# The samples' second-layer mixer put with the second prompt tile, and side stages weighted by time

### Which function is being tuned?

```python
q, k, v = odd_project(x, pos, w_in)              # 1024 x 3072
o = merge_by_denominator(stats)                  # three dilation groups, 16 heads
y = o.reshape(B, T, ODD_MIX) @ w_out             # 1024 x 1024
x = layer_norm(ALPHA * x + y, g, b)
q = (x @ peer_w_q)                               # 1024 x 2048
# scores against sub_keys, top 16 of each half, top 16 of the pairs: eidx, gate
a = gelu(einsum('nhkd,nd->nhk', u[eidx], x))
y = einsum('nhk,nhkd->nd', gate * a, v[eidx])
```

### What does the change do?

All three of the samples' second-layer matmuls, input, output and queries, are done on the weight pieces of tile 1; their attention follows tile 1's attention. The windows merge, the side stages get weights in microseconds, and the steps summed by VectorE are listed apart from the windows.

```diff
--- before.py
+++ after.py
@@ -1081,7 +1081,7 @@
     row_landed, variance, rooted, gathered, normed = [
         k.sem(name, n) for n in ("rows_landed", "variance", "rooted", "quarters_out", "tile_normed")]
     stage = Stage(k, 2 * pieces + 3 * n_t, 1.2)
-    stage.weights[2 * pieces:] = [3.5] * (3 * n_t)
+    stage.weights = [1.0] * (2 * pieces) + [1.5] * (3 * n_t)
     quarter_bank = banks[2]
 
     if held_for:
@@ -2592,18 +2592,20 @@
 
 
 
-IN_WITH, ATTEND_WITH, OUT_WITH = 1, 2, None
+IN_WITH, ATTEND_WITH, OUT_WITH = 1, 1, 1
 WINDOWS = (
-    ("route 0 2", FIRST[0], ()),
-    ("route 0 1", FIRST[0] + 60, ()),
-    ("mixer 0", FIRST[1] + 6, (3,)),
-    ("route 1 0", FIRST[3] - 50, ()),
-    ("nothing", FIRST[3] - 10, (3,)),
-    ("mixer 1", FIRST[3] + 6, (3,)),
-    ("route 1 1", FIRST[4] - 44, ()),
-    ("mixer 2", FIRST[4] - 8, (1, 3)),
-    ("route 1 2", FIRST[5] - 46, ()),
-    ("nothing", FIRST[5] - 10, (3,)),
+    (FIRST[0], "route 0 2"),
+    (FIRST[0] + 60, "route 0 1"),
+    (FIRST[1] + 6, "mixer 0", "route 1 0"),
+    (FIRST[3] - 9,),
+    (FIRST[3] + 6, "mixer 1", "route 1 1"),
+    (FIRST[4] - 4, "route 1 2"),
+    (FIRST[5] - 60,),
+)
+BY_DVE = (
+    (FIRST[0], ()), (FIRST[1] + 6, (3,)), (FIRST[1] + 28, ()), (FIRST[2] + 46, (3,)), (FIRST[2] + 70, ()),
+    (FIRST[3] - 9, (3,)), (FIRST[3] + 21, ()), (FIRST[3] + 44, (3,)), (FIRST[3] + 90, ()),
+    (FIRST[4] - 4, (3,)),
 )
 
 
@@ -2643,7 +2645,7 @@
     @staticmethod
     def by_dve(s):
 
-        return s % 4 in [rows for _, start, rows in WINDOWS if start <= s][-1]
+        return s % 4 in [rows for start, rows in BY_DVE if start <= s][-1]
 
     def count(self, dve, s):
 
@@ -2834,7 +2836,7 @@
         base = 0
         for (a, b), (_, stages) in zip(spans, windows):
             side = side_ticks(k, stages, name, eng, ended, base) if stages else iter(())
-            weights = [0.5] * 2 + [w for st in stages for w in st.weights + [0.5] * 2] if stages else []
+            weights = [0.25] * 2 + [w for st in stages for w in st.weights + [0.25] * 2] if stages else []
             base += len(stages) + 1 if stages else 0
             reached = np.cumsum(weights)
             done = 0
@@ -2910,7 +2912,7 @@
 
 
     r, first, with_samples = ROWS[t], t == 0, t == IN_WITH
-    stages = [] if t == 2 else [transpose_x(k, name + "_x", (t, 2) if with_samples else (t,), SIDE_BANKS)]
+    stages = [] if t == 2 else [lasting(transpose_x(k, name + "_x", (t, 2) if with_samples else (t,), SIDE_BANKS), 2.5)]
     room, qk_s = xs[:, 0:704], xs[:, 0:512]
     qT_s = xs[:, 704:960].rearrange("p (c t) -> p c t", t=NS)
     attention_here = t == ATTEND_WITH
@@ -2926,8 +2928,10 @@
                     b = SIDE_BANKS
                     stages.append(project_shared(k, name + "_in", a["odd_w_in"][0], ((2 * D, D), (0, 2 * D)), out, leaves, stream, t,
                                                  (b[0:2], b[3:6] + b[0:1]), (b[2], b[1])))
+                    lasting(stages[-1], 20)
                 else:
                     stages.append(project_wide(k, name + "_in", a["odd_w_in"][0], ((0, 2 * D), (2 * D, D)), out, stream, t, SIDE_BANKS))
+                    lasting(stages[-1], 16)
                 if first:
                     with ExitStack() as turning:
                         keys = k.sbuf(name + "_keys", [128, 2 * PH, 128], ctx=turning)
@@ -2940,19 +2944,20 @@
                             sp.dma_start(keys[:, :, :], a["peer_sub_keys"][1].rearrange("h c k d -> k (h c) d")).then_inc(keys_in, 16)
                         stages.append(transposes(k, name + "_keys", [([keys[:, 4 * i + j, :] for j in range(4)], keysT[:, 4 * i:4 * i + 4, :])
                                                                      for i in range(4)], SIDE_BANKS, waits=((keys_in, 16),)))
+                        lasting(stages[-1], 4)
                 with ExitStack() as rot:
                     tmp = k.sbuf(name + "_tmp", [128, 4, 256], ctx=rot)
                     if with_samples:
-                        stages.append(rotate_and_store_quarters(k, name + "_rot_s", qk_s, val, o["dil_s"], tmp))
-                    stages.append(rotate_and_store(k, name + "_rot", qk, val, (t,), o["dil_p"], o["dil_s"], tmp))
+                        stages.append(lasting(rotate_and_store_quarters(k, name + "_rot_s", qk_s, val, o["dil_s"], tmp), 3))
+                    stages.append(lasting(rotate_and_store(k, name + "_rot", qk, val, (t,), o["dil_p"], o["dil_s"], tmp), 12))
                 if with_samples:
                     stages.append(turn_quarters(k, name + "_qk_s", qk_s, [(0, 2, qT_s), (2, 2, kT[:, :, SMP])], SIDE_BANKS))
                 groups = [([qk[0:r, 0, at + 128 * (c + j):at + 128 * (c + j + 1)] for j in range(4)], dst(c))
                           for at, dst in ((0, lambda c: qT[:, c:c + 4, :]), (D, lambda c: kT[:, c:c + 4, cols(t)])) for c in range(0, HP, 4)]
-                stages.append(stores_end_beside(k, transposes(k, name + "_qk", groups, SIDE_BANKS)))
+                stages.append(lasting(stores_end_beside(k, transposes(k, name + "_qk", groups, SIDE_BANKS)), 5))
             with ExitStack() as inner:
                 bufs = attention_buffers(k, f"{name}_p{t}", 512 * (t + 1), 512, inner)
-                stages.append(dilated_prompt(k, f"{name}_p{t}", t, qT, kT, val, k.xT, bufs, (2, 4), (6,), 7))
+                stages.append(lasting(dilated_prompt(k, f"{name}_p{t}", t, qT, kT, val, k.xT, bufs, (2, 4), (6,), 7), (19, 30)[t]))
     held_for = None
     if attention_here:
         with ExitStack() as inner:
@@ -2964,7 +2969,7 @@
         z, stats = k.sbuf(name + "_z", [128, D], ctx=outer), k.sbuf(name + "_stats", [128, 16], ctx=outer)
         stages.append(project_out_streamed(k, name + "_out", k.xT, a["odd_w_out"][0], a["ln_mix_g"][1], a["ln_mix_b"][1], stream, gb, z, stats,
                                            tiles, SIDE_BANKS, held_for))
-    stages.append(transpose_x(k, name + "_y", tiles, SIDE_BANKS))
+    stages.append(lasting(transpose_x(k, name + "_y", tiles, SIDE_BANKS), 2.5 if t < 2 else 4.5))
     return stages
 
 
@@ -2990,10 +2995,12 @@
                                          (SIDE_BANKS[0:4],), SIDE_BANKS[4:5]), turn_samples()]
             else:
                 stages = [project_wide(k, name + "_q", w_q, groups, out, stream, t, SIDE_BANKS)]
+            lasting(stages[0], 14 if OUT_WITH == t else 9)
             stages.append(transposes(k, name + "_qT", [([rows[0:r, 128 * (4 * i + j):128 * (4 * i + j + 1)] for j in range(4)],
                                                         qT[:, 4 * i:4 * i + 4, :]) for i in range(4)], SIDE_BANKS))
+            lasting(stages[-1], 4)
         with ExitStack() as inner:
-            routes = {t: [route_tile(1, t, qT, keysT, inner, own=slice(0, r))]}
+            routes = {t: [lasting(route_tile(1, t, qT, keysT, inner, own=slice(0, r)), 48)]}
     if OUT_WITH == t:
         with ExitStack() as inner:
             routes[2] = [route_samples(inner)]
@@ -3071,7 +3078,7 @@
                                                [Stage(k, 1, 15.0), turn, out_rest, Stage(k, 1, 25.0), turn_rest, rest]),
                              [(turn, "early loads"), (out_first, "sync"), (queries, "early loads")])
                 k.side = True
-                work = {"nothing": []}
+                work = {}
                 for t in (2, 1):
                     with ExitStack() as inner:
                         work[f"route 0 {t}"] = [r(0, t, qT, keysT, inner)]
@@ -3087,7 +3094,7 @@
                     for routed, stages in routes.items():
                         work[f"route 1 {routed}"] = stages
             k.side = False
-            experts_and_side_work(k, experts, [(start, work[name]) for name, start, _ in WINDOWS])
+            experts_and_side_work(k, experts, [(start, [stage for part in parts for stage in work[part]]) for start, *parts in WINDOWS])
 
 
 # ---- launch: one core; inputs as the reference has them, the two expert tables side by side ----
```

### What does the profiler show before the change?

How to read it: one execution, slowest core, us unless ns; L and a number is a source line. 1 busy time by engine, 2 the same in 40 slices (tenths; PEclk the granted TensorE clock), 3 DMA queues, 4 the chain that set the end, 5 groups by cost and what they waited for, 6 DMA issues and landing times. The chain is left out here.

```text
span 2196.1 us, 19535 instructions
## 1 busy us (share of the span) xinstructions
PE 1665.8 (76%) x6115; PEld 754.1 (34%) x6115; DVE 1384.4 (63%) x3013; ACT 562.2 (26%) x1760; POOL 725.2 (33%) x612
## 2 busy tenths in 40 slices
PE   7998579957787778878777779768976765557666
PEld 5565355622332322233333333323422322213211
DVE  1564523756667773586648962785597777567665
ACT  1011420022322231243222321242222333212322
POOL 0023000035445442344334442333343433324452
PEclk9995669979999999989899899988997888779998
DMA  7223205059999999999999999988999999999996
GB/s 233 85 80 93 77 2 190 1 247 421 422 421 422 421 402 412 418 407 408 408 420 420 383 420 371 397 300 363 399 422 367 381 419 419 418 421 417 422 410 273
DMA packets 135679, 736.20 MB, mean 335 GB/s; under 512 B 20972, under 2 KB 37240, under 8 KB 56600
## 3 DMA queue, kind: packets, MB, share of 16 engines
q0 software_dynamic: 84480, 608.21, 67.9%
q1 hardware_dynamic: 51096, 126.75, 15.5%
HBM read 729.31 MB, written 5.60 MB: 335 GB/s over the span
## 5 line engine op out<-in xcount | busy, mean ns | idle before, releaser
L2782 PE MATMUL ps<-uv,diag 128*128 128x512 f32 (+1 forms) x1880 | 976.1, 660 | 344.7 <-ACT diag L2758 280.0
L2672 POOL DMA_INDIRECT uv<-in_experts_dram,slots x576 | 692.9, 1203 | 1285.2 <-PE ps L2782 876.2
L2690 DVE CUSTOM_DVE_ANT_0 uv<-uv,x 128x1024 f32<-128x1024 f32 x512 | 624.4, 1226 | 374.9 <-DMA uv<-in_experts_dram,slots 350.5
L2782 PEld LDWEIGHTS ps<-uv,diag 128*128 128x128 f32 (+1 forms) x1880 | 348.3, 198 | 891.6 <-issue 459.9
L2736 ACT ACTIVATE gelu<-dot 128x2 f32<-128x2 f32 x288 | 58.5, 203 | 1054.1 <-DVE dot L2690 1053.8
L2758 ACT ACTIVATE diag<-const,wgt 128x128 f32<-128x128 f32 (+1 forms) x470 | 164.9, 387 | 9.4
L2745 ACT ACTIVATE wgt<-gate,gelu 128x1 f32<-128x1 f32 x576 | 138.1, 287 | 22.2 <-SPq L2888 5.5
L2704 DVE SCALAR_TENSOR_TENSOR acc<-uv,wgt,acc 128x1024 f32<-128x1024 f32 x101 | 129.4, 1282 | 0.8 <-ACT wgt L2745 0.8
L2690 DVE CUSTOM_DVE_ANT_0 uv<-uv,xs 128x1024 f32<-128x1024 f32 x64 | 78.1, 1224 | 79.5 <-DMA uv<-in_experts_dram,slots 77.7
L621 PE MATMUL ps<-stream,xT 128*128 128x512 f32 x224 | 105.8, 614 | 9.6 <-DMA stream<-in_odd_w_in_dram 9.0
L506 PE MATMUL ps<-cache,xT 128*128 128x512 f32 (+1 forms) x160 | 68.5, 568 | 0.9 <-PEq L279 0.7
(11 more groups left out here) (436 smaller groups left out, 1548.5 us busy)
## 6 DMA issues: line engine op xcount, KB each, us to landing
stream<-in_odd_w_in_dram SPq DMA_DIRECT2D x24, 1024.0 KB, 14.9
stream<-in_peer_w_q_dram SPq DMA_DIRECT2D x24, 1024.0 KB, 10.4
stream<-in_cache_dil_kv_dram SPq DMA_DIRECT2D x8, 2048.0 KB, 18.8
cache<-in_even_w_in_dram SPq DMA_DIRECT2D x12, 1024.0 KB, 6.9
stream<-in_odd_w_out_dram SPq DMA_DIRECT2D x12, 1024.0 KB, 15.9
uv<-in_experts_dram,slots POOLq DMA_INDIRECT x576, 12.3
uv<-in_peer_w_q_dram SPq DMA_DIRECT2D x8, 1024.0 KB, 11.9
cache<-in_cache_win_kv_dram SPq DMA_DIRECT2D x8, 256.0 KB
```

What stands on the lines that cost most here:

```text
L2672: self.k.nc.gpsimd.indirect_dma_start(out=self.uv[:, s % RING, :], out_offset=None, in_=self.table, in_offset=bass.IndirectOffsetOnAxis(ap ...
L2690: ins = nc.vector.tensor_tensor_reduce(self.uv[:, s % RING, 0:D], self.uv[:, s % RING, 0:D], x, 1.0, 0.0, ALU.mult, ALU.add, self.dot[:, g ...
L2782: last = nc.tensor.matmul(k.bank(c)[0:m, :], self.diag[:, s % RING, 0:m], self.uv[:, s % RING, D + 512 * c:D + 512 * (c + 1)], start=(j == ...
```

### What were the times without the change?

| | |
|---|---|
| time, median of 3 runs | 2205.53 us (2201.02 to 2206.02) |
| profiled execution | 2197.88 us, span 2196.1 us |
| PE / DVE / ACT / POOL busy | 1665.8 / 1384.4 / 562.2 / 725.2 us |
| bytes moved by DMA | 736.20 MB, of it 608.21 MB by the gathers' queue |
| chain that ended last, largest entry | the gathers' DMA, 13% of the span |

### What happened to the run time?

The kernel now needs 1.5% more time.

The change made the kernel slower: 2236.54 us (median of 4 runs, 2235.67 to 2244.03) against 2204.14 us, a ratio of 1.0151 (95% interval 1.0125 to 1.0177). The profiled execution has a span of 2235.6 us, 39.5 us over that of before; the medians lie 32.4 us apart, as the profiled execution before was 6 us faster than its median.

What follows compares the result with a forecast made beforehand. The prediction took DMA, at 422 GB/s, to bound the kernel where the change acts. 30 us saved, 20 us lost and some 10 us regained made 20 us in all, 2205 to 2185 us, range 2150 to 2225.

Steps and rivals of the forecast that it cites:

- 30 us of weight loads saved: One of three passes over the output and query matrices removed: 12 pieces of 1,024 KB, 12.6 MB, 30 us at 422 GB/s.
- 20 us lost to a denser route and attention: Steps 294 to 412: route gets about 24 steps instead of 36, so DVE outlasts 60 us of gathers by about 20 us.
- 10 us regained in the later steps: Steps 412 to 576 become nearly bare at 2.5 us each; some 10 us regained where the samples' attention used to interrupt.
- PE and DVE are busy about 33 of 50 us: Undisturbed stretch late in the second layer: queues move 422 GB/s, DMA share 1.01, so DMA was taken as the bound.
- bytes that only move: Samples' matmuls, cache loads and routing only move; attention's 8 loads of 2 MB now fall into steps 294 to 412.
- The prediction's case for the other side: Steps 294 to 412: attention's waits and route starve the gather ring 50 us more; about 2225 us; slower given 0.29.

### Why was the prediction wrong?

Forecast were 2185 us, as 30 us of weight loads saved, 20 us lost to a denser route and attention, and 10 us regained in the later steps. Measured were 2236.54 us.

The main cause of the slowdown: the samples' second-layer work was taken from steps 408 to 534, where the gathers bind and PE and DVE have idle time (before, from 1750 to 1900 us, DMA at 418 and 419 GB/s and PE busy at most 34 and DVE 36 of 50 us), and put between steps 294 and 412, where the tile's own projections already keep PE full and its route DVE (in the kernel before, PE 74 of 74 us in the input projection and 44.3 of 45 us in the query projection, DVE 78.5 of 80 us in the route). There it isn't hidden behind the gathers. The gathers wait behind it: between the closing sums of steps 287 and 415, called the stretch here, the time beyond what its bytes take at 422 GB/s, called DMA time lost, rose from 48 to 119 us. With the move undone and all else of the change kept, the kernel took 2195.59 us instead of 2236.54.

- The saving in bytes was right: the 12.6 MB of weights, 30 us, that were forecast, and two 512 KB loads of layer norm vectors that the forecast had not seen, 13.6 MB or 32 us in all.
- The step that failed is the 20 us for a denser route and attention. It should have been 71 us, by which DMA time lost in the stretch rose. The route, the one stage whose price was worked out, lost 20 us, as reckoned, but 5 of them were lost before the change too. The projections were not priced. In the shared query projection PE was busy 54.6 of 56 us while 7 gathers were issued, which waited for PE in 51.6 of them, and DMA ran at 208 GB/s, 28 us more lost than before; the input projection, with PE at 67.7 of 68 us, lost 16 us more, and the rotation behind it 10 us. The input projection has the same matmuls as before; what it lacked was steps, with 9 gathers issued beside it instead of 14.
- Behind this stands a wrong reading of the bound. "PE and DVE are busy about 33 of 50 us" was read in late steps with hardly any side work, and a step that PE sums already takes PE 1.72 us of the 2.5 us of its gathers (1.06 MB at 422 GB/s). What a stage may add to PE behind the gathers is the remaining 0.8 us per step, less than a single 512-column matmul of the projection (0.86 us, two records). The matmuls of the shared query projection take PE 35 us (eight times 3.43 us for the tile and 1.00 us for the samples), its 8 MB of weights 20 us at 422 GB/s. By this estimate the other 15 us want some 20 steps beside them, and 7 gathers were issued there. In the whole stretch PE was busy 420 of 535 us, and the stretch's bytes need 416 us at 422 GB/s. Two such loads would fit into one another only if every stage had both in the right proportion; that is argued from the numbers, and no run reached it.
- The prediction set the samples' attention down as bytes that only move. Moving it alone, with its output projection and queries left apart, changed no bytes and took 2243.49 us, 48 us more than with it apart. In the whole change its weights also gave it 46 of the 118 steps and left 9 and 6 to the input and query projections. Sharing the output and query pieces on top of it, the whole change, gained 7 us of the 30 us that those pieces are worth, as DMA time lost rose by a further 28 us, from 91 to 119 us.
- That misplacing is a smaller part. With the attention given 25 steps and the projections 14 and 11, the kernel took 2221.28 us, 15 us less; with 16 steps for the attention 2220.84 us, no further gain. That the rest is work that doesn't fit agrees with leaving out the attention of samples 4 to 7: the stretch fell by 43.5 us, where its 8.4 MB explain 20, and the kernel took 2196.27 us. It isn't shown apart, as the steps of what was left out went to the other stages.
- The regain in the later steps was half of the forecast. The part behind step 415 became 61.7 us shorter. Of this 57 us are the bytes that left it (13.6 MB saved and 10.6 MB moved into the stretch ahead); about 5 us were regained beyond bytes, where 10 were forecast.
- The prediction's case for the other side, held less likely, named the mechanism that came about: the attention's waits and the route starve the gather ring in that window, at 50 us and 2225 us. It was larger, 71 us, and most of it lay in the projections, which that case didn't name either.
- The weights and windows had no price in the forecast. Without the move they made the kernel faster, 2195.59 us against 2206.08 us; with the move they made it slower than the move with the old weights and windows, 2236.54 us against 2224.13 us. Why they help without it and hurt with it was not tested.

What stays open is how the remaining cost divides among PE, DVE and the waits between the stages: no run took load from one engine alone.

The Trainium skill's Perfetto Trace Analysis, section Roofline, puts the ceiling of a lone core at about 435 GB/s of its 16 DMA engines; the 422 GB/s of the steady stretches lie just under it. Its section Engine Utilization says that in a well-optimized kernel "at least one of the engines should approach full utilization"; here the engine that is full changes from stage to stage, PE in the projections, DVE in the route, DMA in the samples' attention, and each leaves the others partly idle.

### What carries over to other kernels?

When side work is hidden behind a stream of transfers, price a move by what its new neighbours leave free, stage by stage: read the busy time of each engine in the stretch that receives the work, not in the one that is bound by DMA, and subtract the stream's own share first. Sharing a load saves bytes wherever it lies, but it also moves matmuls to where the load is; here 32 us of bytes came with 71 us more of lost DMA time. Weights that spread steps over stages should follow the room that each stage leaves; here this won back 15 us, and a further spread nothing more.

### What did the runs show of the hardware that was not expected?

An f32 matmul of 512 columns stands in the trace as two records (160 records for the 80 matmuls of the tile in the two shared projections), and in an unbroken chain the pair takes 0.86 us (3.43 us for the eight records of four matmuls, in a projection whose granted clock is 1.00 of full speed from 1674 to 1721 us, the 2.4 GHz level). The records' own durations (592 ns and more) overlap. Who counts one record as one matmul halves the price of PE.

The samples' four matmuls on a piece of the query matrix have as many columns each, but 32 output rows. In the same chain their eight records take 1.00 us together, little more than one matmul of the tile.
